# Two transformer layers on eight cores: x split once, the row scale moved behind the projections, and the gate rows spread over the recurrence

## The diff under test

The second split goes: x stays x times the gain, and every tile's result is multiplied by the row scale on its way out of PSUM (DVE, into SBUF: `ffn_z`, `in2_z`); ACT's copies and DVE's shifts and taps then read SBUF. DVE's and ACT's order in the feed-forward is written anew. POOL's splits of x and of two weight tiles go (DVE has the latter), its addition to `hx` is cut into eight. The own tokens' x for the small projections is formed by DVE alone. The gate rows of the first half run in the first group's steps, those of the second half in pairs in four of the second group's steps, in place of the matmuls on zeros. The first step of a group waits for ACT's copy of g only, DVE's copy ends beside it.

```diff
-            for q in range(4):                       # POOL
-                two = slice(2 * q, 2 * q + 2)
-                pool.wait_ge(high_part, 4 * X_NORM2 + q + 1)
-                pool.tensor_tensor(x_lo[:, two, 0:TX], sq[:, two, 0:TX], x_hi[:, two, 0:TX].bitcast(F32),
-                                   ALU.subtract).then_inc(x_split, 1)
             pool.wait_ge(second_loaded, 32)
-            pool.wait_ge(norm_part, 4)
+            pool.wait_ge(raw_split, 4)
+            pool.wait_ge(norm_squares, 3 * KD)
+            for k in range(KD):
+                pool.wait_ge(tiles_used, B_FFN + 30 + 3 * k)
+                pool.tensor_tensor(hx[:, k, N_META:FRAME], hx[:, k, N_META:FRAME], meta_sb[:, k, N_META:FRAME], ALU.add).then_inc(meta_added, 1)
             pool.tensor_copy(hx[:, :, 0:N_META], meta_sb[:, :, 0:N_META]).then_inc(meta_added, 1)
-            pool.tensor_tensor(hx[:, :, N_META:FRAME], hx[:, :, N_META:FRAME], meta_sb[:, :, N_META:FRAME], ALU.add).then_inc(meta_added, 1)
-            pool_splits(B_IN2 + 1, N_TILES)
...
-                    project(slot, psum[:, bank, 0:TX], TX, first=X_NORM2 if (j, half) == (2, 0) and i is None else None).then_inc(tiles_used, 1)
+                    pe.wait_ge(raw_scaled, 2 * (j - 2) + half + 1)
+                    project(slot, psum[:, 2 * (j % 2) + half, 0:TX], TX).then_inc(tiles_used, 1)
...
-                if n >= 4:
+                if n < 8:
+                    pe.wait_ge(raw_scaled, RAW4 + n - 3)
+                else:
                     pe.wait_ge(shifted, n - 3)
-                project(slot, psum[:, n % 4, 0:T2], T2, first=X_NORM4 if s == 3 else None).then_inc(tiles_used, 1)
+                project(slot, psum[:, n % 4, 0:T2], T2).then_inc(tiles_used, 1)
...
-                if tg == 0:
-                    own_gates(0)
...
-                if tg == 0:
-                    pe.wait_ge(gate_sig, 1)
...
                 pe.wait_ge(f_ready, 4 * tg + 4)
-                pe.wait_ge(g_ready, 2 * tg + 2)
+                pe.wait_ge(g_act, tg + 1)
                 for c in range(8):
                     recur(8 * tg + c)
+                    if c == 0:
+                        pe.wait_ge(g_ready, tg + 1)
                     if tg == 0:
                         turn_in(1, (2 * c, 2 * c + 1))
-                        own_gate(KD + c)
+                        own_gate(c)
...
                         pe.wait_ge(cv_act, CV_OUT)
+                        pe.wait_ge(gate_sig, 2)
...
-                    if tg == 1 and c < 5:
-                        keep_warm(2, 3)
+                    if tg == 1 and c < 4:
+                        own_gate(KD + 2 * c)
+                        own_gate(KD + 2 * c + 1)
...
+            def ffn_scale(j, half):                  # DVE
+                dve.wait_ge(tiles_used, B_FFN + (3 * j - 1 if j > 1 else 2 * j) + half + 1)
+                dve.tensor_tensor(ffn_z[:, j % 2, half, :], psum[:, 2 * (j % 2) + half, 0:TX], rms[:, 0:TX], ALU.mult).then_inc(raw_scaled, 1)
...
-            ffn_dve(0)
-            norm_pair(2, hx1, TX, "ffn_pre")
-            norm_pair(3, hx1, TX, "ffn_pre")
-            split_low(dve, B_FFN + RAW_UP + 1)
-            scale_raw(B_FFN + 2, 2, TX)
-            scale_raw(B_FFN + 3, 3, TX)
-            for i in range((NF - 2) // 2):
-                ffn_dve(1, i)
-                ffn_dve(2, i)
-            ffn_dve(NF - 1)
+            for j in range(2, NF):
+                ffn_taps_copy(j)
+                ffn_scale(j, 0)
+                split_low(dve, B_FFN + 3 * j + 1)
+                ffn_taps_add(j, 0)
+                ffn_scale(j, 1)
+                split_low(dve, B_FFN + 3 * j + 2)
+                ffn_taps_add(j, 1)
+                ffn_product(j)
+                split_low(dve, B_FFN + 3 * j + 3)
+                ffn_low(j)
...
             low(2)
             norm_scale(4, T2, 3)
-            scale_raw(B_IN2, 0, T2)
-            norm_pair(0, hx, T2, "mix2")
+            scale(0)
+            scale(1)
+            low(3)
             shift(F_LOW, zl[:, 0, :], 12)
-            scale_raw(B_IN2 + 1, 1, T2)
-            norm_pair(1, hx, T2, "mix2")
+            scale(2)
             shift(F_K, zk[:, 0, :], 4)
-            norm_pair(2, hx, T2, "mix2")
-            norm_pair(3, hx, T2, "mix2")
-            for q in range(4):
-                low_pair(X_NORM4, q, T2)
             low(4)
-            scale_raw(B_IN2 + 2, 2, T2)
+            for k in range(KD):
+                ins = dve.scalar_tensor_tensor(out=x_own[:, k, :], in0=hx[:, k, T2 - XW:T2], scalar=colv("mix2", k, k + 1),
+                                               in1=rms[:, T2 - XW:T2], op0=ALU.mult, op1=ALU.mult)
+            ins.then_inc(x_own_ready, 1)
...
+            act.wait_ge(own_used, O["gates"] + 8)    # ACT, second group, behind the four Silu
+            act.activation(gates2[:, 1, :], psum[:, GATE_BANKS[1], 0:QUARTER], ACT.Copy).then_inc(gate_sig, 1)
...
+            act.wait_ge(gate_sig, 2)
+            act.activation(gates2[:, 1, :], gates2[:, 1, :], ACT.Sigmoid).then_inc(gate_sig, 1)
```

More of the change, by code:

```diff
@@ L249, in bass_transformer_pair @@
         ffn_h = room(2, TX)
+        ffn_z = room(2, 2, TX)
         diag = room(2, P)
@@ L515, in bass_transformer_pair @@
         g_ready = sem("g_ready")
+        g_act = sem("g_act")
         rec_sum = sem("rec_sum")
@@ L618, in conv_half @@
             return psum[:, CONV_BANK, :].rearrange("p (m g t) -> p m g t", m=4, g=2)[:, :, gate, XW - CW:XW]
-        X_RAW0, X_MIX, X_NORM2, X_NORM4 = range(4)
+        X_RAW0, X_MIX = range(2)
         own_place, turns_of = [(0, KD)], [KD] + [0] * (len(own_slots) - 1)
@@ L1166, in _, with ffn_up, ffn_down @@
                 project_raw(slot, psum[:, t, 0:TX], TX, 0).then_inc(tiles_used, 1)
-            def ffn_up(j, k0, i=None):
+            def ffn_up(j):
                 for half in range(2):
[L1170 to L1175, removed]
-                    project(slot, psum[:, bank, 0:TX], TX, first=X_NORM2 if (j, half) == (2, 0) and i is None else None).then_inc(tiles_used, 1)
[L1178 to L1194, removed]
+                    slot = tile_split(pe, B_FFN + 3 * j - 1 + half)
+                    pe.wait_ge(raw_scaled, 2 * (j - 2) + half + 1)
+                    project(slot, psum[:, 2 * (j % 2) + half, 0:TX], TX).then_inc(tiles_used, 1)
+            def ffn_down(j, tile):
+                slot = tile_split(pe, tile)
+                pe.wait_ge(hidden_high, j + 1)
+                down(slot, j % 2, j + 1, j == 0).then_inc(tiles_used, 1)
+            for j in range(NF - 1):
+                if j > 0:
+                    ffn_up(j + 1)
+                ffn_down(j, B_FFN + 3 * j + 4)
+            ffn_down(NF - 1, B_FFN + 3 * NF - 1)
             turn_post(3)
@@ L1305, in own_gate @@
                 own_rows("gates", g, GATE_BANKS[g // KD], x_own[:, g % KD, XW - TO:XW])
-            def own_gates(half):
-                for g in range(half * KD, (half + 1) * KD):
-                    own_gate(g)
             def conv_sum(r):
@@ L1727, in low_raw @@
                 ins.then_inc(raw_split, 1)
[L1729 to L1742, removed]
             def norm_rows(n, gain, behind):
@@ L1981, in _ @@
             norm_scale(2, TX, 3)
-            scale_raw(B_FFN, 0, TX)
-            scale_raw(B_FFN + 1, 1, TX)
-            split_low(dve, B_FFN + 3)
[L1986 to L2001, removed]
-                    dve.wait_ge(ffn_scaled, trips(4, 2 * j + half + 1))
-                    c = ffn_c[:, par, half, :]
-                    for back in (1, 2):
-                        ins = dve.scalar_tensor_tensor(out=c[:, back:TX], in0=psum[:, 2 * par + half, 0:TX - back],
-                                                       scalar=taps[:, par, 3 * half + 2 - back:3 * half + 3 - back],
-                                                       in1=c[:, back:TX], op0=ALU.mult, op1=ALU.add)
-                        if back == 1:
-                            ins.then_inc(ffn_mid, 1)
-                            dve.wait_ge(ffn_mid, trips(4, 2 * j + half + 1))
-                        else:
-                            ins.then_inc(done, 1)
-                if j == 0:
-                    norm_pair(0, hx1, TX, "ffn_pre")
-                    norm_pair(1, hx1, TX, "ffn_pre")
-                dve.wait_ge(ffn_gelu, trips(2, j + 1))
-                dve.wait_ge(ffn_conv_u, trips(2, j + 3))
-                dve.tensor_tensor(ffn_h[:, par, :], ffn_g[:, par, :], ffn_c[:, par, 1, :], ALU.mult).then_inc(ffn_whole, 1)
-                split_low(dve, B_FFN + (3 * j + 3 if j > 0 else RAW_UP), i, (0, 1, 2) if j > 0 else (0, 1))
-                dve.wait_ge(hidden_high, trips(2, j + 1))
-                dve.tensor_tensor(h_lo[:, par, :], ffn_h[:, par, :], h_hi[:, par, :].bitcast(F32), ALU.subtract).then_inc(hidden_low, 1)
@@ new lines, in ffn_taps_add @@
+            def ffn_taps_add(j, half):
+                par, c, z = j % 2, ffn_c[:, j % 2, half, :], ffn_z[:, j % 2, half, :]
```

(149 more changed lines are left out.)

38 lines of the change are left out of this document (18 added, 20 removed).

## The computation

```python
def rmsnorm(x, g):
    return x * lax.rsqrt(mean(x * x, axis=-1, keepdims=True) + 1e-6) * g

# layer 1, feed-forward: 22 blocks of 128 hidden columns, two halves (gate, up) each
h  = rms_norm(x, norm_ffn_pre)
gu = causal_dwconv(h @ w_ffn_up, ffn_conv_w)      # 3 taps along the tokens
g, up = split(gu, 2)
y  = (gelu(g) * up) @ w_ffn_down
x  = x + rms_norm(y, norm_ffn_post)

# layer 2, on 16 meta tokens + x
z = rmsnorm(h, g_mix) @ w_in                      # conv, recurrence inputs, gate_logits
zf = zf + (token_shift(zf) - zf) * mu             # recurrence inputs only
o  = wkv7_scan(r, decay, k, v, kk, a)             # in chunks of 16 tokens, 17 of them
gate_a, gate_b = split(sigmoid(gate_logits), 2)
h = h + (gate_a * y_a + gate_b * y_b) @ w_o
```

## The kernel as it stood

| | before |
|---|---|
| time, median of 3 | 705.09 us (704.41 to 713.73) |
| profiled execution: its own time / span of the core shown | 710.86 / 709.3 us |
| spans of the eight cores | 688.5 to 709.3 us |
| PE busy | 573.3 us (81%) |
| DVE busy | 422.1 us (60%) |
| ACT busy | 275.9 us (39%) |
| POOL busy | 113.2 us (16%) |
| weights and rows moved | 133.56 MB, mean 188 GB/s |

### Its profile

How to read it: one execution, slowest core, us unless ns; L and a number is a source line. 1 busy time by engine, 2 the same in 40 slices (tenths; PEclk the granted TensorE clock), 3 DMA queues, 4 the chain that set the end, 5 groups by cost and what they waited for, 6 DMA issues and landing times.

```text
span 709.3 us, 13615 instructions; the slowest of 8 cores (688.5 to 709.3 us)
## 1 busy us (share of the span) xinstructions
PE 573.3 (81%) x5031; PEld 487.1 (69%) x5031; DVE 422.1 (60%) x778; ACT 275.9 (39%) x501; POOL 113.2 (16%) x92
## 2 busy tenths in 40 slices
PE   6999999997989999999977987969989972000575
PEld 6997988876889999999867757846977752000122
DVE  4678667668777777777668684523254217398400
ACT  6365555555545555555655644202322011000100
POOL 0000000003020000000001157101200004376741
PEclk9999999999999999999989999967877676555576
DMA  7797433623767876665612439376033724989994
GB/s 220 210 289 218 137 116 100 188 74 91 223 206 222 248 237 187 182 200 181 185 55 82 157 119 282 135 237 238 1 104 144 267 91 130 324 289 343 317 332 170
DMA packets 34080, 133.56 MB, mean 188 GB/s; under 512 B 3808, under 2 KB 5344, under 8 KB 30432
## 3 DMA queue, kind: packets, MB, share of 16 engines
q1 hardware_dynamic: 24800, 99.14, 44.5%
q0 software_dynamic: 9216, 33.56, 14.2%
HBM read 132.55 MB, written 0.13 MB: 187 GB/s over the span
## 4 chain that ended last, share of the span: by engine, by line
PE 64%; DVE 15%; issue 9%; DMA 5%; ACT 4%; another core or an unknown queue 1%; DVEq 1%; POOL 0%; ACTq 0%; SPq 0%; POOLq 0%
PE psum L848 16%; PE psum L906 8%; PE psum L890 7%; PE psum L1357 6%; PE psum L1205 4%; PE psum L1152 3%; DMA big<-expert_v,big 3%; PE psum L1661 2%; PE psum L1434 2%; DMA ring<-w_ffn 2%; DVE w_lo L602 2%; DVE big L2399 2%; PE psum L1348 1%; PE psum L1302 1%
## 5 line engine op out<-in xcount | busy, mean ns | idle before, releaser
L602 DVE TENSOR_TENSOR w_lo<-ring,w_hi 128x1024 fp32r<-128x1024 f32 x105 | 128.2, 1221 | 51.5 <-ACT w_hi L588 51.0
L588 ACT ACTIVATE w_hi<-ring 128x1024 fp32r<-128x1024 f32 x107 | 112.5, 1055 | 54.6 <-DVE big L1997 23.6
L848 PE MATMUL psum<-x_hi,w_hi 128*128 128x256 f32 (+1 forms) x368 | 106.4, 289 | 10.0 <-DVE w_lo L602 5.8
L848 PE MATMUL psum<-x_lo,w_hi 128*128 128x256 f32 (+1 forms) x368 | 105.8, 288 | 0.0
L848 PE MATMUL psum<-x_hi,w_lo 128*128 128x256 f32 (+1 forms) x368 | 105.7, 287 | 0.0
L1661 PE MATMUL psum<-big 128*32 128x256 f32 x256 | 32.1, 523 | 83.1 <-issue 73.0
L1661 PEld LDWEIGHTS psum<-big 128*32 128x32 f32 x256 | 11.5, 134 | 103.2 <-issue 102.8
L848 PEld LDWEIGHTS psum<-x_hi,w_hi 128*128 128x128 f32 x368 | 71.7, 195 | 12.7 <-issue 12.0
L848 PEld LDWEIGHTS psum<-x_lo,w_hi 128*128 128x128 f32 x368 | 71.3, 194 | 0.7
L848 PEld LDWEIGHTS psum<-x_hi,w_lo 128*128 128x128 f32 x368 | 71.6, 194 | 0.0
L906 PE MATMUL psum<-x_hi,w_hi 128*128 128x256 f32 x192 | 57.6, 300 | 2.9 <-DVE w_lo L602 2.6
(11 more groups left out here) (376 smaller groups left out, 1086.3 us busy)
## 6 DMA issues: line engine op xcount, KB each, us to landing
ring<-w_ffn SPq DMA_DIRECT2D x66, 512.0 KB, 4.5
ring<-w_in SPq DMA_DIRECT2D x33, 512.0 KB, 4.7
own_late<-w_own SPq DMA_DIRECT2D x14, 1024.0 KB, 12.0
big<-w_own SPq DMA_DIRECT2D x13, 1024.0 KB, 8.0
big<-w_cmp SPq DMA_DIRECT2D x8, 512.0 KB, 7.2
ring<-w_out SPq DMA_DIRECT2D x8, 512.0 KB, 4.1
big<-w_rg SPq DMA_DIRECT2D x8, 320.0 KB, 5.8
hx<-x_t SPq DMA_DIRECT2D x2, 512.0 KB, 7.2
```

The source lines that it names most:

```text
L588: act.activation(w_hi[:, n % RING, :], ring[:, n % RING, :], ACT.Copy).then_inc(high_ready, 1)
L602: eng.tensor_tensor(w_lo[:, n % RING, :], ring[:, n % RING, :], w_hi[:, n % RING, :].bitcast(F32), ALU.subtract).then_inc(low_ready2 if n ...
L848: mm = pe.matmul(dst, w[:, slot, k * P:(k + 1) * P], x[:, k, t0:t0 + width], start=(n == 0), stop=(n == 3 * len(chunks) - 1))
```

## Measured

New time over old: 0.9855, so faster.

The changed kernel took 693.77 us (693.0 to 695.36, four runs) against 704.75 us for the kernel before on the same chip: ratio 0.9855, 95% interval 0.9827 to 0.9884, so about 10.2 us or 1.4% faster. The forecast was 696 us, in a range of 690 to 703.

The account below looks back on a forecast made before the run. The prediction took PE to set the pace up to the second layer. It summed 705.1 - 4.2 - 4.3 - 0.9 - 0.4 = 695.3 us, said 696 us for small new waits, range 690 to 703.

Parts of the forecast that it names:

- The second projection waits 4.2 us for the low part of the normalised x: Second projection: without the second split of x the tile starts once its weights are split, winning the whole 4.2 us.
- Of the 8.6 us of waits for weights split late in the feed-forward half was counted: Start of the feed-forward: PE's 8.6 us of waits partly stay because weights land late, so 4.3 us are won.
- DVE has room for the scaling of each tile: Feed-forward: scalings add 0.9 us a round of three tiles, DVE has some 2.2 us to give; nothing counted.
- The slower kernel that this might have made: Feed-forward: scalings delay the next split 0.9 us in 20 rounds, losing 18 us: 713 us; slower by over 2%, chance 0.06.
- The move of the gate rows: Recurrence: 3.59 us of PE ahead of the carries, less 2.7 in the second group's steps; 0.9 us won.
- The first step overlaps with one copy of g: First recurrence step of each group: overlapping it with a copy of g wins 0.4 us for both groups.

Follow-up runs that it names:

- the first execution of before: The kernel before, unchanged, in the execution whose profile was shown ahead of the forecast, with a lower granted clock on one die: 710.86 us.
- the execution of 706.41 us: The kernel before, unchanged, run again as a second execution, the source of the stretches given for before: 706.41 us.
- a related kernel: Changed kernel with gate rows put back, loads into the first half's freed slots held until after the first recurrence step: 692.2 us, ratio 0.9773 to before.

## Review

### Why the prediction was right, and where one of its terms was not

The main cause of the measured gain is that x is no longer split a second time. With that gone the feed-forward's stretch fell from 205.2 to 200.7 us and the second projection's from 76.5 to 72.2, 8.8 us where 10.2 were measured. Every execution with x split once in the feed-forward needs 199.7 to 201.1 us there, every one with x split twice 203.7 to 205.2; in the second projection it is 71.9 to 72.3 against 76.5 to 76.7. The experiments ran on two chips, and the medians agree. The times point the same way: with x split once and the gate rows left where they were the kernel took 0.978 (0.964 to 0.992) of the time before, with the gate rows moved alone 0.9945 (0.9897 to 0.9992). In the feed-forward the new order of DVE's and ACT's work came with the same edit, and its share was not taken apart.

- **The second projection waits 4.2 us for the low part of the normalised x, and the whole of it was counted.** Right: the wait is gone and the stretch is 4.3 us shorter. PE's wait for the key norm's root behind it grew from 2.1 to 3.8 us on core 0, so part of the 4.3 came from smaller waits that were not taken apart.
- **Of the 8.6 us of waits for weights split late in the feed-forward half was counted, 4.3 us.** Right in size: 4.5 us by the stretches, 3.0 against the first execution of before. The reason given for leaving the other half, weights that land late and go on landing late, was not borne out: on core 0 PE's waits for split weights fell from 8.7 to 2.3 us, well over half, and ACT's waits for the feed-forward's weights to land from 14.8 to 1.1 us in sum. A new wait of PE of 2.1 us, for the hidden block, gave part of it back; the forecast did not have it.
- **DVE has room for the scaling of each tile, and nothing was counted for it.** Right: DVE is busy for 16.29 of 20 us instead of 14.66, and PE for 20.00 in both. The slower kernel that this might have made did not come.
- **The move of the gate rows: 3.59 us of PE won ahead of the carries, less 2.7 us in the second group's steps, leaves 0.9.** This is the step that failed, though the sum hid it. It priced the move by PE's time alone. By the stretches 2.3 us were won ahead of the g carries. Two larger effects of the weight slots were not seen.
  - First, the gate rows of the first half used to free four slots at once, and the four 1 MB loads that went out then stopped PE. In the execution of 706.41 us it stopped on every core: on two of eight within the carries, for 3.4 and 4.2 us, and on the others, and one of the two again, in the first recurrence step, for 1.3 to 3.6 us. PE went on 1.2 to 1.5 us after a late 16 KB packet of an instruction queue had landed. With the rows spread over the steps the stretch from the carries to the first step is at most 5.0 us on every core, where the slowest of before needed 10.0, and the first group's eight steps take 14.8 us instead of 18.6. The first execution of before, which the forecast was made from, had these stops too: 2.6 and 2.1 us on the core shown. With the gate rows put back and only these loads held until the first step, the stretch from the carries fell from 8.7 to 4.4 us at the median.
  - Second, the second half's rows free their slots later, by 24 to 38 us on two cores looked at; the weights of the output rows land late, PE waits 3.3 to 4.9 us for them, the granted clock from group norm to scores is 0.77 instead of 0.84, and 5.9 us are given back between group norm and scores (32.9 to 38.8). With both halves' rows in the first group's steps that stretch was 31.6 us.
- **The first step overlaps with one copy of g: 0.4 us for both groups.** Right in size as far as seen: ACT's copy ends 0.2 us before DVE's, PE goes on from ACT's, once a group, and in the first group its wait ahead of the first step is 1.4 us on every core where it was 1.6 to 2.1. The rows of one such place (core 4):

```profile
454.17 1.03 ACT L2719 ACTIVATE big<-psum 128x1024 f32<-128x1024 f32 x1 [8.00 <-PE psum L1407]
454.18 1.23 DVE L2219 COPY big<-psum 128x1024 f32<-128x1024 f32 x1 [0.65 <-PE psum L1407]
...
455.45 0.68 PE L1418 MATMUL psum<-big 64*64 64x64 f32 x16 [1.38 <-ACT big L2719]
```

The term of 0.9 us came out near by luck, because the two unseen effects nearly cancel. With the gate rows moved alone, on the kernel before, the group norm began 6.5 us earlier (542.9 to 536.4) and the tail to the scores grew by 6.4 us, and the time was the same within 2% (0.9945, 0.9897 to 0.9992).

### What to carry to other kernels

Moving matmuls that read streamed weights moves the release of their buffers. Price both: what waits for the loads that now start later, and what the loads that used to start together were disturbing. A wait for a slot cost nothing where it stood here and showed up some 30 us later as DMA in the chain. And where the slowest of many cores is the metric, look at a stretch on every core, not at one core or at the median: the same stop fell into one stretch on some cores and into the next on others. Idle time of PE with "issue" and no releaser beside a full DMA is the sign to look for.

### What the runs showed of the hardware

A burst of four 1 MB loads just issued from SP stopped PE within a run of small matmuls, at a place with no semaphore wait: 15 stops of 2.5 to 6.1 us in four executions of three kernels. The stretch took 9.2 and 10.0 us on two cores and 4.2 to 4.7 on six in one execution, and 3.5 to 4.9 on all eight, in a related kernel, once the burst was issued later. Each stop ended 1.0 to 1.6 us after a 16 KB packet of an instruction queue had landed that started only within the stop. After one such stop, of 4.2 us, the granted clock stood at 0.50 (1.2 GHz) for some microseconds of small matmuls, where it was 1.00 (2.4 GHz) ahead of it. Why six cores of eight were hit in the carries in one kernel and two of eight in another was not tried.
